# Low halves of split operands on VectorE instead of GpSimd, in a hybrid decoder layer

### What does this kernel compute?

```python
h = _layer_norm(x, ln_emb_g, ln_emb_b)
z = h @ w_in[l]                                       # 512x1024 by 1024x5168
u, q, kv_c, kv_s, kv_w, g_nsa, g_mix = jnp.split(z, cuts, axis=-1)
y_ssm = _s5_branch(u, ...)                            # states by associative scan over 512 steps
y_nsa = _nsa_branch(q, kv_c, kv_s, kv_w, g_nsa, ...)  # blocks = chunks of kv_c + cmp_pos, then MLP
mixed = (gate_ssm * y_ssm + gate_nsa * y_nsa) @ w_out[l]
h = _layer_norm(DEEPNORM_ALPHA * h + mixed, ...)
h = _layer_norm(DEEPNORM_ALPHA * h + _memory_cross_attention(h, mem, ...), ...)
h = _layer_norm(DEEPNORM_ALPHA * h + _swiglu(h, ffn_w_in[l], ffn_w_out[l]), ...)
```

### What was edited?

The low halves of tiles 1 to 15 and all low halves of the input are computed on VectorE, at set places in its program; GpSimd keeps tile 0. The additions of the block positions to `Xc` move from GpSimd to VectorE as well. The memset of `Mst` stays on GpSimd and comes right after tile 0. ScalarE's splits of tiles 2 and 3 come earlier in its program. Semaphores follow (their declarations are left out here).

```diff
@@ -422,14 +421,16 @@
                 copy(hHi[:, k, :], hF[:, k, :]).then_inc(hhi_ready, 1)
                 if k == 1:
                     split(1)
+                elif k == 5:
+                    split(2)
             act.activation(sp["dt"][:, :], ptab[:, PT["ldt"]], ACT.Exp).then_inc(s5_exp_ready, 1)
-            split(2)
+            split(3)
             act.wait_ge(s5_args_ready, 1)
             act.activation(sp["er"][:, :], sp["er"][:, :], ACT.Exp).then_inc(s5_exp_ready, 1)
             act.wait_ge(s5_args_ready, 2)
             act.activation(sp["s"][:, :], sp["th"][:, :], ACT.Sin).then_inc(sin_ready, 1)
             act.activation(sp["s2"][:, :], sp["th"][:, :], ACT.Sin, scale=0.5).then_inc(sin_ready, 1)
-            for c in range(3, 6):
+            for c in range(4, 6):
                 split(c)
 
             act.wait_ge(w_used, used("u", 3))
@@ -603,33 +604,10 @@
 
         @block.gpsimd
         def _(pool):
-            def lo(c):
-
-                pool.wait_ge(w_hi_ready, c + 1)
-                pool.tensor_tensor(wlo[SLOT_OF[c]][:, :], slot[SLOT_OF[c]][:, :], whi[c % 2][:, :].bitcast(F32),
-                                   ALU.subtract).then_inc(w_lo_ready, 1)
-
-            def h_lo(k):
-                pool.wait_ge(hhi_ready, k + 1)
-                pool.tensor_tensor(hLo[:, k, :], hF[:, k, :], hHi[:, k, :].bitcast(F32), ALU.subtract).then_inc(hlo_pool, 1)
-
-            lo(0)
-            for k in range(0, KT, 2):
-                h_lo(k)
-                lo(k // 2 + 1)
-            for c in range(5, SPLIT_TILES):
-                lo(c)
-                if c == 6:
-                    pool.memset(Mst[:, 0:CH - 1, :, :], 0.0).then_inc(m_zero, 1)
-
-            pool.wait_ge(ptab_landed, 16)
-            pool.wait_ge(xc_landed, 8 * 16)
-            pool.wait_ge(s_done, 4)
-            for zz in range(2):
-                for o in (1, 0):
-                    pos = ptab[:, PT["pos"]][:, 16 * zz + 8 * o:16 * zz + 8 * o + 8]
-                    pool.tensor_tensor(Xc[o][:, zz], Xc[0][:, zz], pos[:, None, :, None].to_broadcast([P, NKV, 8, 32]),
-                                       ALU.add).then_inc(xc_ready, 1)
+            pool.wait_ge(w_hi_ready, 1)
+            pool.tensor_tensor(wlo[SLOT_OF[0]][:, :], slot[SLOT_OF[0]][:, :], whi[0][:, :].bitcast(F32),
+                               ALU.subtract).then_inc(w_lo_first, 1)
+            pool.memset(Mst[:, 0:CH - 1, :, :], 0.0).then_inc(m_zero, 1)
             for u in range(UNITS):
                 pool.wait_ge(winv_ready, u + 1)
                 pool.tensor_scalar(Sr[u % SRING][:, :], Sr[u % SRING][:, :], winv[:, u:u + 1],
@@ -673,17 +651,35 @@
             scale_shift(2)
             scale_shift(3)
             dve.wait_ge(ptab_landed, 16)
-            def h_lo(k):
-                dve.wait_ge(hhi_ready, k + 1)
-                tt(hLo[:, k, :], hF[:, k, :], hHi[:, k, :].bitcast(F32), ALU.subtract).then_inc(hlo_dve, 1)
-            for k in HF_BY_DVE:
+            def lo(c):
+
+                dve.wait_ge(w_hi_ready, c + 1)
+                tt(wlo[SLOT_OF[c]][:, :], slot[SLOT_OF[c]][:, :], whi[c % 2][:, :].bitcast(F32), ALU.subtract).then_inc(
+                    w_lo_ready, 1)
+
+            def h_full(k):
                 g, b = ptab[:, PT["lng"]][:, k:k + 1], ptab[:, PT["lnb"]][:, k:k + 1]
                 dve.wait_ge(h0_turned, k + 1)
                 dve.tensor_scalar(hown[:, k, :], bank[H0_BANKS[k]][:, T - OWN:T], g, b, ALU.mult, ALU.add)
                 dve.tensor_scalar(hF[:, k, :], bank[H0_BANKS[k]][:, :], g, b, ALU.mult, ALU.add).then_inc(hf_dve, 1)
-                if k == 5:
-                    h_lo(1)
-            for k in range(3, KT, 2):
+
+            def h_lo(k):
+                dve.wait_ge(hhi_ready, k + 1)
+                tt(hLo[:, k, :], hF[:, k, :], hHi[:, k, :].bitcast(F32), ALU.subtract).then_inc(hlo_ready, 1)
+
+            h_full(0)
+            h_full(2)
+            h_full(4)
+            h_lo(0)
+            lo(1)
+            h_lo(1)
+            h_full(5)
+            h_lo(2)
+            h_full(6)
+            h_full(7)
+            h_lo(3)
+            lo(2)
+            for k in range(4, KT):
                 h_lo(k)
             dve.memset(warm[:, :], 1.0)
             dve.memset(eps[:, :], EPS)
@@ -697,6 +693,7 @@
             link(tt(v["th"], v["aim"], v["dt"], ALU.mult))
             link(dve.tensor_scalar(v["k"], v["th"], 1.0 / TWO_PI, ROUND, ALU.mult, ALU.add))
             link(dve.tensor_scalar(v["k"], v["k"], -ROUND, None, ALU.add))
+            lo(3)
             for part in (PI_A, PI_B, PI_C):
                 link(dve.scalar_tensor_tensor(out=v["th"], in0=v["k"], scalar=-part, in1=v["th"], op0=ALU.mult, op1=ALU.add))
             dve.tensor_scalar(v["th"], v["th"], 3.1415925, -3.1415925, ALU.min, ALU.max).then_inc(s5_args_ready, 1)
@@ -734,6 +731,7 @@
                 return t[:, 0, i, :], t[:, 1, i, :]
 
 
+            lo(4)
             cmul(LP, 1, 1, LP, 0, power(LP, 0))
             cmul(LP, 2, 2, LP, 0, power(LP, 1))
             cmul(LP, 4, 4, LP, 0, power(LP, 3))
@@ -743,8 +741,11 @@
                 dve.tensor_copy(LD[:, :, 6 - i, :], LP[:, :, i, :])
             link(dve.tensor_copy(ET[:, :, 0, :], LP[:, :, 7, :]))
             cmul(LD, 0, 4, LD, 4, power(LP, 3))
+            lo(5)
             cmul(FP, 0, 8, LD, 0, (v["fr"], v["fi"]))
             for e in range(1, 6):
+                if e == 4:
+                    lo(6)
                 cmul(ET, e, 1, ET, e - 1, power(ET, e - 1))
 
             Ct = [ptab[:, PT[n]].rearrange("p (g c) -> p g c", c=GC) for n in ("cr", "ci")]
@@ -760,8 +761,11 @@
             bb = [Bt[ri][:, :, None, :].to_broadcast(shape) for ri in range(2)]
             for ri, (x, y, op) in enumerate(((0, 1, ALU.subtract), (1, 0, ALU.add))):
                 dst = Pw[:, ri]
+                lo(7 if ri == 0 else 9)
                 tt(dst, bb[x], f[0], ALU.mult)
                 link(tt(Ptmp[:, :, :, :], bb[y], f[1], ALU.mult))
+                if ri == 0:
+                    lo(8)
                 link(tt(dst, dst, Ptmp[:, :, :, :], op))
             dve.memset(done1[:, :], 0.0).then_inc(s5_in_ready, 1)
             lam = [LP[:, ri].rearrange("p j g -> p g j")[:, :, :, None].to_broadcast(shape) for ri in range(2)]
@@ -770,15 +774,19 @@
             for ri in range(2):
 
                 tt(Otmp[:, :, :, :], cc[0], lam[ri], ALU.mult)
+                lo(10 if ri == 0 else 12)
                 link(tt(Ptmp[:, :, :, :], cc[1], lam[1 - ri], ALU.mult))
                 for q in range(2):
                     here, dst = slice(64 * q, 64 * q + 64), Ost[64 * ri:64 * ri + 64, :, q, :, :]
                     if ri == 0:
                         last = tt(dst, Otmp[here], Ptmp[here], ALU.subtract)
+                        if q == 0:
+                            lo(11)
                     else:
                         last = dve.scalar_tensor_tensor(out=dst, in0=Otmp[here], scalar=-1.0, in1=Ptmp[here], op0=ALU.mult,
                                                         op1=ALU.subtract)
                 link(last)
+            lo(13)
             dve.wait_ge(ctab_landed, 16)
             tt(skip[:, :, :], ptab[:, PT["d"]][:, :, None].to_broadcast([P, NG, GC]),
                ident[:, None, P - GC:P].to_broadcast([P, NG, GC]), ALU.mult).then_inc(o_ready, 1)
@@ -816,6 +824,8 @@
 
             for e in range(3):
                 advance(2 << e, 1 << e, (NCH - OCH) >> (e + 1), e, 2 << e)
+                if e:
+                    lo(13 + e)
             advance(24, 16, 3, 3, 16)
             advance(24, 8, 2, 4, 32)
             advance(56, 24, 1, 5, 1)
@@ -824,10 +834,18 @@
             dve.memset(done1[:, :], 0.0).then_inc(scan_done, 1)
             own_states(dve.tensor_copy, 0)
 
+            def positions(zz):
+                for o in (1, 0):
+                    pos = ptab[:, PT["pos"]][:, 16 * zz + 8 * o:16 * zz + 8 * o + 8]
+                    tt(Xc[o][:, zz], Xc[0][:, zz], pos[:, None, :, None].to_broadcast([P, NKV, 8, 32]), ALU.add).then_inc(
+                        xc_ready, 1)
+
+            dve.wait_ge(s_done, 4)
+            positions(0)
             dve.wait_ge(w_used, used("q", 7))
             tt(qP[:, :].rearrange("p (n d) -> p n d", d=HD), bank[0][:, :].rearrange("p (n d) -> p n d", d=HD),
                ctab[:, CT["qscale"]][:, :, None].to_broadcast([P, NPAIR, HD]), ALU.mult).then_inc(qp_ready, 1)
-
+            positions(1)
 
             dve.wait_ge(wst_ready, 8)
             dve.memset(hidK[:, :, :, NCMP:32], 0.0)
@@ -1050,7 +1068,10 @@
 
             def split_tile(c):
 
-                pe.wait_ge(w_lo_ready, c + 1)
+                if c == 0:
+                    pe.wait_ge(w_lo_first, 1)
+                else:
+                    pe.wait_ge(w_lo_ready, c)
                 return whi[c % 2], wlo[SLOT_OF[c]]
 
             def split_products(o, w, h, start, stop):
@@ -1116,7 +1137,7 @@
```

(7 more changed lines are left out.)

### What did one profiled run look like?

How to read it: one execution, slowest core, us unless ns; L and a number is a source line. 1 busy time by engine, 2 the same in 40 slices (tenths; PEclk the granted TensorE clock), 3 DMA queues, 4 the chain that set the end, 5 groups by cost and what they waited for, 6 DMA issues and landing times.

```text
span 375.5 us, 5255 instructions; the slowest of 8 cores (370.0 to 375.5 us)
## 1 busy us (share of the span) xinstructions
PE 338.4 (90%) x2119; PEld 211.7 (56%) x2119; DVE 188.2 (50%) x387; ACT 114.6 (31%) x204; POOL 75.5 (20%) x45
## 2 busy tenths in 40 slices
PE   0799999999859998999999997999999899997765
PEld 0679988878738848946468853537353233331111
DVE  2698999999979984502756624022302100000004
ACT  3584244433321135432567710023112201010200
POOL 0176466575202820000045200000000000000000
PEclk9999999999979999999999999699999699998997
DMA  6993299131049999999999989999999999999980
GB/s 198 315 327 117 72 120 199 59 112 58 2 130 310 271 362 315 336 338 315 332 337 339 348 251 328 317 344 351 323 295 343 341 341 303 317 336 345 337 276 30
DMA packets 32840, 98.44 MB, mean 262 GB/s; under 512 B 7384, under 2 KB 8920, under 8 KB 32560
## 3 DMA queue, kind: packets, MB, share of 16 engines
q1 hardware_dynamic: 27920, 93.97, 76.1%
q10 hardware_dynamic: 4896, 4.13, 6.0%
HBM read 94.81 MB, written 0.26 MB: 253 GB/s over the span
## 4 chain that ended last, share of the span: by engine, by line
PE 58%; DVE 24%; DMA 12%; issue 3%; ACT 2%; SPq 0%; POOL 0%; DVEq 0%
PE bank L1045 52%; DMA slot<-w_fout 10%; PE bank L1074 4%; DVE Pw L648 4%; DVE Ptmp L648 3%; DVE cm L648 3%; DMA xtok<-xw 2%; DVE Ost L648 2%; PE bank L1095 1%; DVE Otmp L648 1%; DVE hF L683 1%; DVE LP L648 1%; DVE sp_th L701 1%; DVE Cbd L756 1%; DVE bnst L654 1%
## 5 line engine op out<-in xcount | busy, mean ns | idle before, releaser
L1045 PE MATMUL bank<-slot,aT 128*64 128x512 f32 (+2 forms) x352 | 73.4, 571 | 0.9 <-ACT aT L381 0.9
L609 POOL TENSOR_TENSOR wlo<-slot,whi 128x1024 fp32r<-128x1024 f32 x16 | 46.9, 2933 | 70.0 <-ACT whi L388 66.9
L1045 PEld LDWEIGHTS bank<-slot,aT 128*64 128x64 f32 x352 | 25.5, 147 | 39.9 <-issue 36.4
L388 ACT ACTIVATE whi<-slot 128x1024 fp32r<-128x1024 f32 x16 | 16.9, 1058 | 51.0 <-PE bank L1045 51.0
L1045 PE MATMUL bank<-slot,sT 128*64 128x512 f32 x88 | 24.4, 654 | 8.0 <-DMA slot<-w_fout 8.0
L1045 PE MATMUL bank<-whi,hHi 128*128 128x512 f32 x64 | 27.6, 432 | 1.8 <-ACT H L381 1.3
L1045 PE MATMUL bank<-wlo,hHi 128*128 128x512 f32 x64 | 27.0, 422 | 0.0
L1045 PE MATMUL bank<-hHi,whi 128*128 128x512 f32 x64 | 25.2, 393 | 0.4 <-POOL wlo L609 0.4
L635 POOL TENSOR_SCALAR Sr<-Sr,winv,gates 128x512 f32<-128x512 f32 x16 | 12.3, 768 | 65.2 <-DVE winv L921 65.1
L951 DVE SCALAR_TENSOR_TENSOR hres<-hres,bank 128x512 f32<-128x512 f32 x3 | 2.1, 688 | 45.7 <-PE bank L1045 45.7
L1045 PE MATMUL bank<-hHi,wlo 128*128 128x512 f32 x64 | 24.9, 390 | 0.0
(11 more groups left out here) (247 smaller groups left out, 560.4 us busy)
## 6 DMA issues: line engine op xcount, KB each, us to landing
slot<-w_fin SPq DMA_DIRECT2D x32, 512.0 KB, 19.2
slot<-w_fout SPq DMA_DIRECT2D x22, 512.0 KB, 18.7
slot<-w_finb SPq DMA_DIRECT2D x16, 384.0 KB, 16.5
slot<-w_q SPq DMA_DIRECT2D x8, 512.0 KB, 4.7
slot<-w_w SPq DMA_DIRECT2D x8, 512.0 KB, 9.9
slot<-w_gms SPq DMA_DIRECT2D x8, 512.0 KB, 14.1
slot<-w_gmn SPq DMA_DIRECT2D x8, 512.0 KB, 18.1
slot<-w_nsa SPq DMA_DIRECT2D x8, 512.0 KB, 18.9
```

The source lines that it names most:

```text
L388: act.activation(whi[c % 2][:, :], slot[SLOT_OF[c]][:, :], ACT.Copy).then_inc(w_hi_ready, 1)
L609: pool.tensor_tensor(wlo[SLOT_OF[c]][:, :], slot[SLOT_OF[c]][:, :], whi[c % 2][:, :].bitcast(F32), ALU.subtract).then_inc(w_lo_ready, 1)
L1045: return pe.matmul(o, w, a, start=start, stop=stop)
```

### How fast was the old version?

| | before |
|---|---|
| time, median of 2 runs | 402.22 us (396.19 to 408.26) |
| time of the profiled execution | 377.49 us |
| its span on the slowest core | 375.5 us |
| TensorE matmul (PE) busy | 338.4 us, 90% |
| VectorE (DVE) busy | 188.2 us, 50% |
| ScalarE (ACT) busy | 114.6 us, 31% |
| GpSimd (POOL) busy | 75.5 us, 20% |
| moved by DMA | 98.44 MB, mean 262 GB/s |

### What happened to the run time?

The edit saved 1.5% of the run time.

| | before | after |
|---|---|---|
| median of the timed runs | 377.82 us (10 runs, 376.49 to 408.26) | 372.1 us (11 runs, 370.89 to 387.15) |
| ratio to before | | 0.9845, 95% interval 0.9821 to 0.987 |
| mean span of the eight cores, profiled execution | 373.4 us | 369.4 us |
| DVE busy | 188.2 us | 171.6 us |
| POOL busy | 75.5 us | 17.9 us |

The kernel became 1.55% faster, which is 5.9 us of 377.8 (4.9 to 6.8) and within the 2%. The 402.22 us that stood as the time before was the median of two executions, of 408.26 and 396.19 us; with eight more the median is 377.82 us. In some executions of these kernels two or more cores had a mean granted clock of 0.93 or less (0.83 at the lowest) and took some 5 to 22 us longer, so the ratio goes by the other executions, and the spans given for the experiments by the other cores.

A forecast was written before the change was run, and what follows sets the result against it. VectorE's skip product was taken to hold back TensorE and a weight-load stream saturated to the end; TensorE gains 8 us, but loads start only about 4 us earlier, so 4 to 5 us of 375.5 (1.2%): 397 us, range 388 to 404.

The forecast's parts named there:

- within the 2%: Whole kernel: the outcome class of a time within 2% of before, given a chance of 0.65.
- VectorE's sum: VectorE up to the skip product: 30 us of holds off, 18 us of low halves and waits on; end near 100.5 us.
- The waits for high halves: VectorE waiting for ScalarE's high halves: about 4 us near 31 to 35 us and 2 us before the ninth.
- TensorE's sum: TensorE after its state products: restart about 5 us earlier plus most of 3 us of low clock, 8 us; 4 become waits.
- The 3 us that the low clock was thought to cost: TensorE's first tile after the gap, at clock 0.57 against 1.00: a shorter gap should spare most of 3 us.
- The side that did not come: TensorE waits on late low halves, about 0.7 us for 15 tiles, time 412 us; slower by over 2% had chance 0.08.
- the step from the sum to the time: Whole kernel: a sum of 4 to 5 us of 375.5, or 1.2%, became a predicted 397 us.

### Why was the prediction right in its mechanism and wrong in its number?

**The main cause** of the measured 5.9 us (ratio 0.9845): the weight loads that wait for VectorE's skip product (the last of its state-space setup) start about 4 us earlier, and the stream behind them is saturated until the end (the DMA engines are 90% busy or more in all slices of the kernel after from the thirteenth to the 38th). Over the eight cores of the profiled executions the first of these loads leaves at 105.4 us before and 101.5 after, and from it to the landing of the last weights that the chain waits for it takes 259.5 and 259.8 us: the stream is shifted, not shortened. With only the kernel's weight loads and the moves behind them held back, to 104 to 108 us, the mean span of the cores at a granted clock above 0.94 was 376.8 us beside 376.7 of the kernel before, so by this measure all the gain was gone (by the slowest core, 381.85 beside 383.69 us, 1.8 us of it may have stayed). With only TensorE held back, 5.0 of the 6.5 us stayed that the kernel after had gained by the same measure. The first of these loads now waits for TensorE's state products, which end at 101.7 us, and no longer for VectorE: a still faster VectorE would not start it earlier.

**Why the loads start earlier**, as forecast: GpSimd's subtractions no longer hold VectorE. With the low halves of tiles 1 to 15 alone put back on GpSimd, VectorE ended its setup at 106.3 us instead of 100.2, with 15 operations fewer, and the kernel was only 0.9 us faster than before. In the kernel before a 128x2048 subtraction took 4.36 us beside a GpSimd subtraction and 2.29 without. Four GpSimd additions of zeros put into the kernel after did the same to four VectorE operations, brought the skip product some 7 us later and the mean span up by 8.6 us. The Trainium skill, page "SBUF — State Buffer", section "Who interferes with whom", says that "A DVE instruction with two SBUF inputs contends with a GpSimd instruction that reads SBUF, not with one that only writes it". By that rule the memset, which only writes, should not hold such an operation, and the trace agrees: beside the GpSimd memset of 3.09 us at 54.47 in the kernel before, VectorE's two-input groups at 54.76 and 55.05 took 0.26 and 0.43 us, as they do alone, and the four additions, which read, held one VectorE operation each.

**VectorE's sum** (30 us of holds taken off, 18 us of low halves and 6 us of waits put on), forecast to end the skip product near 100.5 us: 100.2 on the profiled core. A low half was put at 1.2 us and took 1.22. The waits for high halves were put at about 6 us and came to 7.2. GpSimd took 2.35 to 2.4 us for an undisturbed one, 1.9 times as long; the Trainium skill, page "GPSIMD Engine Reference", section "Engine selection", has about two times for operations with two inputs, and the trace agrees.

**TensorE's sum**, forecast as 8 us of lead that mostly turns into waits for the last weights: it was 8.3 us ahead when it transposed the q projection (135.6 instead of 143.9 us), 10.0 ahead when the feed-forward part's tiles began (285.4 instead of 295.4) and 3.7 ahead at the last matmuls of the profiled pair. 5.1 us of that went into longer waits for the last weights, 8.0 before and 13.1 after. The 3 us that the low clock was thought to cost were 2.6: the first v tile went from 8.4 to 5.8 us. With the gap of 4.8 us put back alone the mean span rose by 1.5 us.

**The side that did not come:** TensorE waiting for low halves that stand late in VectorE's program. On no core of the kernel after does TensorE wait for one. It did come when VectorE was held again: 3.9 us in two waits on one core with the four added operations, 2.3 or 2.4 on the others.

**The steps that failed.** First, the step from the sum to the time: "1.2%" was taken off 402.22 us to give 397 us, with a range of 388 to 404, though the profiled execution itself had taken 377.49. The 402.22 was the median of two executions, of 396.19 and 408.26 us, and seven of the ten executions timed in the end took 376.5 to 379.1 us; no granted clock is on record for the two long ones. Taken off the 377.5 us that the sum had been read from, the forecast would have been 373 us, and 372.1 were measured. Second, a size: 4 to 5 us were forecast and 5.9 (4.9 to 6.8) measured. The profiled pair shows 4.0 us of it as a mean over the cores (373.4 and 369.4 us), with loads that start 3.9 us earlier; the profiled execution of the kernel after took 373.65 us, 1.5 above its median, so part of the shortfall may be scatter. A term was left out: the block positions, which in the kernel before hold VectorE's scan, 3.69 and 3.82 us for two groups that take 0.40 and 0.55 after. With them alone put back on GpSimd the mean span rose by 1.9 us and TensorE waited 1.5 to 2.9 us for the scan on seven of eight cores, but the slowest cores (370.13 and 371.91 us beside 370.97) showed no difference, so it is open how much of the missing microsecond or two is theirs.

### What carries over to other kernels?

When a slower engine's help holds the faster engine for longer than the work would take there, moving the work over can pay: here 1.22 us of VectorE's own time replaced a hold of about 2.1 us, and VectorE ended earlier with 15 operations more. Then ask what waits for that engine besides the busiest one. TensorE's idle gap looked like the price and was worth 1.5 us; the weight loads behind the same semaphore were worth nearly all of the gain, because the stream behind them was saturated, and most of what its start gained arrived at its end. Ask also what sets that start next: here it is TensorE's state products. And before a percentage is turned into a time, compare the stated time with that of the profiled execution: here 402.22 and 377.49 us, 24.7 us apart where a gain of 4 to 5 us was forecast.

### What did the runs show of the hardware that was not expected?

- A hold on VectorE follows the length of the GpSimd operation, not that of its own. A group of three 128x16 operations took 2.68 us beside a GpSimd subtraction and 0.59 without, a 128x2048 one 4.36 and 2.29: about 2.1 us each time, near the 2.35 to 2.4 us of an undisturbed GpSimd operation. Beside GpSimd's 128x512 subtractions of 1.28 and 1.31 us two VectorE operations of 128x16 took 1.21 and 1.26 us in the kernel before and 0.17 after, a hold of 1.04 and 1.09 us.
- Operations of VectorE with one tensor input were held too, and not only subtractions and products of two: a `tensor_scalar` of 64x256 took 2.47 us in the kernel before and 0.28 in the kernel after. The GpSimd subtraction beside it stands first:

```profile
57.52 2.43 POOL L609 TENSOR_TENSOR wlo<-slot,whi 128x1024 fp32r<-128x1024 f32 x1
57.63 2.47 DVE L756 TENSOR_SCALAR Cbd<-ptab 64x256 f32<-64x256 f32 x1
```

- It works both ways. GpSimd's subtractions of the same size took 2.4 us beside short VectorE operations and up to 4.54 us (start 76.18 in the kernel before) beside the 128x2048 ones.
- A wait of 4.5 us on TensorE was followed by a granted clock of 0.50 (from 108 to 111 us of the kernel before, that is 1.2 GHz), and one of 4.8 us by 0.67 and 0.88 over two windows. After the gap of 0.6 us in the kernel after it stayed at 1.00.
